# The attention stage of a fused two-layer decode step: query rows swapped ahead of the keys' copies, scores between two half units, the samples' softmax and products placed at other steps

### What does this kernel compute?

```python
q, k, v = qkv_proj(h, w_qkv, b_qkv, pos)          # 16 query heads, 4 KV heads of 64; partial rotary
scores = einsum('bnqkgd,bnskd->bnkgqs', qb, kw) * HEAD_DIM ** -0.5   # blocks of 128, own and previous block
scores = where(mask, scores, -inf)
probs = sink_softmax(scores, sink)                # exp(s - m) / (sum + exp(sink - m))
o = einsum('bnkgqs,bnskd->bnqkgd', probs, vw) ; return o @ w_o, ...
# the samples: one query each against 128 cached rows and their own new row, same softmax
```

### What does the change do?

Four edits, all in `stage_attention`.

1. SP issues partner(0) and partner(1) ahead of keys(0) instead of behind it. They no longer land in `part`, which the keys' own rotary still uses, but in the first slot of the score buffer `S`, which GpSimd zeroes with a third memset; they have semaphores of their own (`s_early`). partner(3) moves ahead of weights(2). GpSimd's first sink copy, which writes into that slot, waits until the two units have been rotated.
2. The first five units use four banks: unit 4 shares `acc` with unit 0. TensorE issues U(4, 0) ahead of the key rows and S(0), and U(4, 1) between S(0) and S(1). S(1) waits for eviction 3 instead of eviction 4. ScalarE issues eviction 4, with its `high(2)`, ahead of exps(0) instead of behind it.
3. In a step with two half units TensorE issues the first half, V(n - 1), S(n + 2), the second half, T(n).
4. The last part of the samples' softmax moves ahead of normal(29) on VectorE, its use on TensorE and ScalarE to step 29, and the two calls of `sample_values` to steps 30 and 31.

```diff
...
         flat = lambda x: x[:].rearrange("p a b -> p (a b)")
-        banks = [acc[:]] + [flat(pS[i])[:, 512 * j:512 * j + 512] for i in range(2) for j in range(2)]
+        banks = [acc[:]] + [flat(pS[i])[:, 512 * j:512 * j + 512] for i, j in ((0, 0), (0, 1), (1, 0))]
         tb = [pT[:, 2 * i:2 * i + 2].rearrange("p g j c -> p (g j) c") for i in range(2)]
...
         s_part, s_cs, s_in, s_kd, s_zero, s_r, s_rot = [sem("part0"), sem("part1")], sem("cs"), sem("in"), [sem("kd0"), sem("kd1")], sem("zero"), sem("r"), sem("rot")
+        s_early = [sem(f"early{i}") for i in range(2)]
         s_third = [sem(f"third{i}") for i in range(3)]
...
+        def partners(q):
+
+            return S[:, 0].rearrange("p g c -> p (g c)")[:, q * TT:(q + 1) * TT] if q < 2 else part[:, third[q % 3]]
+
+        def landing(q):
+
+            return (s_early[q], 64) if q < 2 else (s_third[q % 3], 64 * ((q - 2) // 3 + 1))
+
         def thirds_for(n):
...
                 sp.wait_ge(s_q, q + 1)
-                sp.wait_ge(s_rot, max(q, 1))
-                swap(part[:, third[q % 3]], query(q), s_third[q % 3])
+                if q < 2:
+                    sp.wait_ge(s_zero, 3)
+                else:
+                    sp.wait_ge(s_rot, q if q >= 5 else 1)
+                swap(partners(q), query(q), landing(q)[0])
...
             sp.dma_start(sinks[:], io["at_sink"].to_broadcast([128, HEADS])).then_inc(s_in, 16)
-            keys(0)
             partner(0)
             partner(1)
+            keys(0)
             partner(2)
+            partner(3)
             weights(2)
-            partner(3)
             weights(3)
...
         def _(pool):
-            for x in parts:
+            for x in parts + [S[:, 0].rearrange("p g c -> p (g c)")]:
                 pool.memset(x, 0.0).then_inc(s_zero, 1)
...
             pool.wait_ge(s_in, 32)
+            pool.wait_ge(s_rot, 4)
             sink(0)
-            pool.wait_ge(s_rot, 2)
             for i in range(2):
...
                     pe.wait_ge(s_low, p - 1)
-                if half == 0 and q >= FIRST:
-                    pe.wait_ge(s_q, q if q > FIRST else 1)
-                out = banks[q if q < FIRST else 0][:, 0:TT]
+                if half == 0 and q >= FIRST - 1:
+                    pe.wait_ge(s_q, q if q >= FIRST else 1)
+                out = banks[q if q < FIRST - 1 else 0][:, 0:TT]
                 for b in range(DB // 2 * half, DB // 2 * half + DB // 2):
...
                 if n < 2:
-                    pe.wait_ge(s_q, 3 + 2 * n)
+                    pe.wait_ge(s_q, 3 + n)
                 pe.wait_ge(s_rot, 2 + thirds_for(n))
...
                 unit(q, 1)
+            unit(FIRST - 1, 0)
             k_rows()
             scores(0)
-            unit(FIRST - 1, 0)
             unit(FIRST - 1, 1)
...
                     turn_caches(t)
-                for q, half in halves:
+                for q, half in halves[:1]:
                     unit(q, half)
...
                     scores(n + 2)
-                if n == STEPS - 1:
-                    sample_values(0)
+                if n >= STEPS - 2:
+                    sample_values(n - STEPS + 2)
                 if k == LAST and 1 <= t <= 4:
...
                     scores(n + 2)
+                for q, half in halves[1:]:
+                    unit(q, half)
                 if (k, t) == (LAST, 4):
...
                     pe.transpose(acc[:, 0:WIN], ST[:], ident).then_inc(s_R, 1)
-                if (k, t) == (LAST, 6):
+                if (k, t) == (LAST, 5):
                     pe.wait_ge(s_P1, 2)
...
                 turn(n)
-            sample_values(1)
             values(STEPS - 1)
...
                 p, t = unit_of(q)
-                bank = banks[q if q < FIRST else 0]
+                bank = banks[q if q < FIRST - 1 else 0]
                 act.wait_ge(s_done, q + 1)
...
             act.activation(ksrow, rows[0:DEC, 512:768], ACT.Copy).then_inc(s_kev, 1)
+            evict(FIRST - 1)
             exps(0)
-            evict(FIRST - 1)
             for n in range(STEPS):
...
                     act.activation(ST[:], pST, ACT.Copy).then_inc(s_ST, 1)
-                if (k, t) == (LAST, 6):
+                if (k, t) == (LAST, 5):
                     act.wait_ge(s_PT1, 1)
...
             def rope_query(q):
-                dve.wait_ge(s_third[q % 3], 64 * (q // 3 + 1))
-                rope(query(q), part[:, third[q % 3]], third[unit_of(q)[1]], 2 + q)
+                dve.wait_ge(*landing(q))
+                rope(query(q), partners(q), third[unit_of(q)[1]], 2 + q)
...
                     masked(n + 1)
+                if (k, t) == (LAST, 5):
+                    dve.wait_ge(s_e1, 2)
+                    ch.link(dve.tensor_tensor(den1[:], den1[:], es1[:], ALU.add))
+                    ch.link(dve.reciprocal(den1[:], den1[:]))
+                    dve.tensor_scalar(R[:], R[:], den1[:], None, ALU.mult).then_inc(s_P1, 1)
+                    dve.wait_ge(s_P1, 1)
+                    dve.tensor_scalar(diag[:], ident, R[:, WIN:WIN + 1], None, ALU.mult).then_inc(s_P1, 1)
                 normal(n)
...
                     ch.link(dve.tensor_scalar(nm1[:], mx1[:], -1.0, None, ALU.mult))
-                if (k, t) == (LAST, 5):
-                    dve.wait_ge(s_e1, 2)
-                    ch.link(dve.tensor_tensor(den1[:], den1[:], es1[:], ALU.add))
-                    ch.link(dve.reciprocal(den1[:], den1[:]))
-                    dve.tensor_scalar(R[:], R[:], den1[:], None, ALU.mult).then_inc(s_P1, 1)
-                    dve.wait_ge(s_P1, 1)
-                    dve.tensor_scalar(diag[:], ident, R[:, WIN:WIN + 1], None, ALU.mult).then_inc(s_P1, 1)
             dve.wait_ge(s_o1, 2)
...
             dve.wait_ge(s_vs, 2)

```

### What did one profiled run look like?

The page is one execution under the profiler, slowest core; times in us unless marked ns, Lnnn a source line. Parts: engine busy times, 40 slices in busy tenths (PEclk is TensorE's granted clock), DMA queues, the critical chain, the costliest instruction groups (busy, mean ns, idle before and its releaser), DMA issues. The chain is left out here.

```text
span 2757.1 us, 52825 instructions
## 1 busy us (share of the span) xinstructions
PE 2586.7 (94%) x21466; PEld 2432.2 (88%) x21466; DVE 1454.8 (53%) x2782; ACT 1123.4 (41%) x2250; POOL 892.7 (32%) x719
## 2 busy tenths in 40 slices
PE   4989989989789999999999999998988999999998
PEld 2769888878678999999999998887988999999997
DVE  6358787246677211212212253876686666565665
ACT  5447632325454311302202343666465444434334
POOL 1122211147720222112222312112168874445442
PEclk7999999999889999999999999999999999999999
DMA  8878777798771222222222322213222331111112
GB/s 333 332 261 262 234 243 244 215 199 202 196 242 37 92 92 70 91 92 77 92 78 84 93 77 58 69 40 91 66 62 83 92 92 50 47 51 51 51 47 78
DMA packets 383641, 342.28 MB, mean 124 GB/s; under 512 B 116152, under 2 KB 353148, under 8 KB 376462
## 3 DMA queue, kind: packets, MB, share of 16 engines
q1 hardware_dynamic: 352508, 298.37, 35.3%
q10 hardware_dynamic: 25458, 21.57, 2.7%
q0 software_dynamic: 5440, 19.00, 1.9%
HBM read 258.75 MB, written 78.78 MB: 122 GB/s over the span
## 5 line engine op out<-in xcount | busy, mean ns | idle before, releaser
L1400 PE MATMUL t_acc<-t_area,wH 128*128 128x258 f32 (+1 forms) x1552 | 465.8, 300 | 16.6 <-DVE shared L1818 5.3
L1401 PE MATMUL t_acc<-t_area,wH 128*128 128x258 f32 (+1 forms) x1552 | 460.3, 297 | 0.0
L1402 PE MATMUL t_acc<-t_area,wL 128*128 128x258 f32 (+1 forms) x1552 | 460.0, 296 | 0.0
L554 POOL TENSOR_TENSOR wL<-raw,wH 128x1024 fp32r<-128x1024 f32 x62 | 148.8, 2401 | 712.3 <-ACT wH L677 712.3
L1400 PEld LDWEIGHTS t_acc<-t_area,wH 128*128 128x128 f32 x1552 | 295.6, 190 | 23.4 <-issue 11.9
L1401 PEld LDWEIGHTS t_acc<-t_area,wH 128*128 128x128 f32 x1552 | 295.8, 191 | 0.2
L1402 PEld LDWEIGHTS t_acc<-t_area,wL 128*128 128x128 f32 x1552 | 295.5, 190 | 0.1
L1693 DVE SCALAR_TENSOR_TENSOR X<-t_acc,mod,X 128x258 f32<-128x258 f32 (+4 forms) x456 | 237.1, 531 | 105.6 <-PE t_acc L1402 75.0
L575 PE MATMUL t_acc<-twoH,wH 128*128 128x344 f32 x768 | 249.5, 325 | 6.3 <-DVE twoL L897 5.3
L1355 POOL TENSOR_TENSOR wL<-raw,wH 128x512 fp32r<-128x512 f32 x126 | 169.5, 1351 | 258.6 <-ACT wH L1531 257.5
L577 PE MATMUL t_acc<-twoH,wL 128*128 128x344 f32 x768 | 246.3, 321 | 0.0
(11 more groups left out here) (559 smaller groups left out, 6657.3 us busy)
## 6 DMA issues: line engine op xcount, KB each, us to landing
ada_ring<-in_ada_w SPq DMA_DIRECT2D x24, 1024.0 KB, 9.1
shared<-in_ada_w SPq DMA_DIRECT2D x24, 1024.0 KB, 6.3
raw<-in_mlp_up SPq DMA_DIRECT2D x84, 256.0 KB, 2.9
t_plain<-in_mlp_down SPq DMA_DIRECT2D x84, 256.0 KB
raw<-in_mlp_down SPq DMA_DIRECT2D x32, 512.0 KB, 4.2
raw<-in_mlp_up SPq DMA_DIRECT2D x30, 512.0 KB, 4.2
kvrb_hx<-hx_saved ACTq DMA_DIRECT2D x16, 516.5 KB, 4.4
kvr_work<-scr_L SPq DMA_DIRECT2D x16, 516.0 KB, 6.0
```

The lines of the kernel that those rows point to most:

```text
L554: pool.tensor_tensor(low, raw_of(w), high.bitcast(F32), ALU.subtract).then_inc(s_low, 1)
L1400: pe.matmul(out, high, h, start=begin, stop=False, skip_group_check=True)
L1401: pe.matmul(out, high, l, start=False, stop=False, skip_group_check=True)
L1402: return pe.matmul(out, low, h, start=False, stop=end, skip_group_check=True)
```

### How fast was the old version?

| | |
|---|---|
| median of 3 runs | 2765.29 us (2763.38 to 2769.98) |
| profiled execution | 2759.18 us, of which the span is 2757.1 us |
| attention stage in the trace | from about 1688 to 1909 us, 221 us |
| TensorE busy in the whole span | 2586.7 us, 94% |
| VectorE, ScalarE, GpSimd busy | 1454.8, 1123.4, 892.7 us |

### Did it help?

Run time stayed within half a per cent, up by 0.26%.

The changed kernel takes 2771.55 us (median of 20 runs, 2765.09 to 2778.34) against 2762.42 for the kernel before (20 runs beside it, 2756.21 to 2772.71). The ratio is 1.0026, 95% interval 1.0015 to 1.0037, so 7.2 us more, between 4.1 and 10.2: clear of zero, and no change by the bound of 0.3%, beyond which the interval reaches. The time lies just inside the forecast's range of 2758 to 2772, but the forecast's sum said +1.1. Its first profiled execution took 2777.95 us, with a span of 2774.9, at the upper end of the 20.

The account below looks back on a forecast made before the run. TensorE was the engine to follow, with gains only at the two ends. Terms -2.7 + 0.2 + 1.3 + 0.1 + 1.3 + 1.5 - 0.6 = +1.1 us on the 2765.29 median gave 2766 us, no change, range 2758 to 2772.

Parts of the forecast that it names:

- slower: Rival, chance 0.16: single bank and late rotary set the pace, full delay at every transition; +7.2 us, 2772 us.
- Front: Start to step 5: T(0) 4.9 us earlier, 2.2 lost again by U(8, 0), leaving 2.7 us earlier.
- clock rival: Front: TensorE's idle time around T(0) brings back the half clock, costing under 1 us; no separate chance given.
- The forecast's sentence on the Trainium skill (ScalarE: Activation LUTs, What ACT_TABLE_LOAD costs): Front: 1.38 us of drain beside the table load would make T(0) 3.5 earlier, the whole sum 1.4 us worse.
- Steps 6 to 9 and 14 to 17: Single-half steps follow steps of two: the later landing is not covered, 1.3 us later each, bounds 0.8 and 1.7.
- Steps 9 to 11: T(11)'s rows queue behind the 1 MB cache copy, so a later issue costs only 0.1 us, bounds 0 and 1.7.
- the other outcome by the Trainium skill (DMA: Bandwidth & Descriptors, Queues, rings and completion order): Steps 9 to 11: if completion is not FIFO for an issuing engine, the sum is 1.6 us worse.
- Restart of a half unit: Steps of two halves: the eviction hidden only by T leaves 0.1 at 12 places; 0.2 us taken, bounds 0 and 1.2.
- None in steps 17 to 23: Expected profile: no brackets in steps 17 to 23; wrong if T and U show brackets in steps 18 to 23.
- Steps 23 to 25: T(25) waits on the last rotary, part of the 2.2 hidden by a cache load: 1.5 us later, bounds 1.0 and 2.2.
- End: Moved `sample_values` fills two waits, T(29) about 0.9 later, V(31) waits for its copy: 0.6 us earlier, bounds 0 and 1.2.
- The clock, no term: Tail: nothing in the sum; low clock at the end named only with the slower rival, for the tenth beyond the range.

Follow-up runs that it names:

- e11_fill_tail: Changed kernel plus useless matmuls in four tail waits (12 before T(25), 8 before step 29's samples' products, 4 before T(29), 6 before V(31)); ratio to kernel before 0.9994.
- e5_fill: Changed kernel plus 12 useless matmuls of a unit's shape ahead of the wait before T(25) only; ratio to the kernel before 1.0029.
- e6_pairs: Changed kernel with the second half unit behind the scores only where the next step has two half units too; ratio to the kernel before 1.0006.
- e1_front: Kernel before plus the front edits alone, half units kept together and the samples' work at its old place; ratio to the kernel before 0.9989.
- e13_front_again: The front edits alone on the kernel before, run once more on another chip; ratio to the kernel before 0.9985.

### Why was the prediction right, and where not?

**Right for part of the reason.** The time held because the terms are small against 0.3%, and in part by luck. The forecast counts from 2765.29, the median of three runs; from 2762.42, the median of 20, the same sum gives 2763.5 and the same range ends at 2769, below the 2771.55 measured. The +7.2 is the number of the rival *slower*, but not its sum: that had 7.3 for the four changes from two halves to one, 1.2 for the bank's turns and -1.3 for the front, and the profile shows 1.29 + 0.17 + 0.88 + 1.73 = 4.1, no bracket at the bank from U(18, 0) on, and -2.1. The rest came from a term that the forecast had too small, the start of a divided unit, and from one that it had not at all, the low clock of the tail.

- *Front, -2.7 forecast, -2.1 measured.* The chain (weights, `high(2)`, table load, exps(0)) was right link by link. What failed is the first link: SP issued weights(2) at 1715.82 - 3.30 = 1712.5, not 1711.0. The term is SP's cost of a partner: partner(2) and (3) took 6.39 together for 2 x 2.64, the first two 5.50. Landing in 4.1 was as in the earlier trace rows. So T(0) was 3.3 to 3.7 earlier. The clock rival's "under 1 us" held here: with 3.4 us at half clock T(1) lost 1.8 against T(0), in e11_fill_tail with 6.8 us 3.0, in e5_fill with none at this place 1.3, and T(8) is at -1.79, -1.80 and -1.77. The forecast's sentence on the Trainium skill (ScalarE: Activation LUTs, What ACT_TABLE_LOAD costs) gave 3.5 earlier; the number agrees by luck and the reason does not: the load starts 0.02 after `high(2)` ends and the first Exp 0.02 after the load, so there are no 1.38 us of drain here.
- *Steps 6 to 9 and 14 to 17, +1.3 and +1.3 forecast.* T(9) lost 1.29 against T(8), T(17) lost 0.88 against T(16): the mechanism and the waiter as forecast, the second too large, inside its bounds of 0.8 and 1.7.
- *Steps 9 to 11, +0.1 forecast.* T(10) lost 0.31 against T(9): it waits 0.19 for normal(10), which takes 2.67 instead of 1.22 beside GpSimd's weight difference. T(11) gained 0.13 back, so +0.17. The shared queue does cover it: partner(11) was issued at 1779.19 - 3.30 = 1775.9, 1.1 later than before, and its rows landed at 1780.6, 0.3 earlier, 8.55 behind the cache copy's issue for 8.35 before. Of the other outcome by the Trainium skill (DMA: Bandwidth & Descriptors, Queues, rings and completion order), 1.6 worse, nothing shows.
- *Restart of a half unit, +0.2 forecast for all, bounds 0 and 1.2.* This is the mis-sized term at full clock: about 0.15 for each split step, +0.87 from T(17) to T(23) and 0.64 in steps 5, 6 and 12 to 14, 1.5 in all. I had priced the eviction behind T and forgotten that the extra start costs by itself, though the earlier trace rows had the 0.40 of a first matmul. "None in steps 17 to 23" was right for brackets behind U(17, 0) and wrong for cost: a start leaves no bracket.
- *Steps 23 to 25, +1.5 forecast, bounds 1.0 and 2.2.* +1.73: 1.04 up to T(24), 0.88 of it the wait for the cache's load, which I had not named, then 0.69 in T(25).
- *End, -0.6 forecast.* At full clock V(31) moved by 2.75 - 3.58 = -0.8 from T(25) to the end, with T(29) 0.92 later, as forecast. Right, but only in the filled kernel.
- *The clock, no term.* In the six other profiles with the samples' new end V(31) came 0.70, 2.32, 2.98, 5.46, 7.48 and 12.46 later against T(25), with 3.5, 6.7, 9.3, 14.7, 19.5 and 31.6 us at half clock between them; in the filled one -0.83, with none. Each less the -0.83, over its half clock, gives 0.41 to 0.47: some 0.43 us lost for each us at half clock. With the old end it is less regular: 0.12 us for 3.3, 1.07 for 3.4, 6.22 for 14.3 and 6.42 for 17.8. The step of the forecast that failed here priced each wait of TensorE in the tail at its own length and left the low clock to a mishap beyond the range. At the front that was right, since VectorE sets the pace there; in the tail, by the price of 0.43 (0.50 if it set the pace all the time), it is mostly TensorE.

**The sum closes** within the noise when the clock is taken from all runs, each of which lists its mean granted clock over the whole program. Twice what it lacks to 1.00, times the span, gives 170.3 us at half clock in the changed kernel (20 runs, 167 to 173), 169 in its 12 runs on another chip, 157.5 in the kernel before (35 runs beside those, 154 to 161) and 145.2 in e11_fill_tail (12 runs, 140 to 151). The changed kernel's 12.8 more are 5.5 us at 0.43. With +2.75 at full clock that is +8.2, for +7.2 measured. The filled one has 12.2 less than before, -5.2, so -2.5 in all, for -1.7 measured (2763.0 x 0.0006). The price itself is an estimate from the tail: over all 280 runs on record, compared within each kernel and chip, a span is longer by 0.30 us for each us at half clock (0.27 to 0.33). By that price the two sums are +6.6 and -0.9, inside the measured intervals as well. That the 12.8 lie in the tail is shown only by the profiles there, 31.6 and 9.3 against 0.

**What stays open.** Which of the two edits costs the clock is not settled. The samples' move alone has 169 us (163 to 175) for 158, so it seems enough; but the whole change without the split has it too and shows 158 (154 to 162). The late halves alone show 161; e6_pairs and e5_fill, in which T(25) hardly waits, still 166 and 165. What is shown is that filling all four waits keeps the clock up, and that filling the first alone does not. The kernel before with filling has 152 us for 159, worth 2 to 3 us, which its time neither shows nor excludes. Nor do the runs show why a clock that falls in one execution stays up in the next: e1_front and e13_front_again are one kernel, with 3.3 and 17.8 us in their profiles.

### What carries over to other kernels?

Where TensorE stands in several waits of 1 to 2 us close together, reckon with a low clock behind them, in some executions if not in all, and try matmuls that serve nothing in those waits before moving the work. Work put later in a step is nearly free only while the next step has the same shape: list the places where the shape changes and pay the delay at each. And a unit cut in two pays its start twice, without any wait to be seen.

### What did the runs show of the hardware that was not expected?

- GpSimd's weight difference held VectorE up: 2.73 for 0.69 and 2.61 for 0.52 beside it, each lasting until it had ended. It does so in the other kernels too, wherever a difference falls on a normal(n): normal(9), (10), (17) and (18) take 3.24, 2.67, 2.84 and 2.68 in the changed kernel's first profile, where late units have moved the differences, and 1.99, 1.22, 1.96 and 1.22 in the kernel before, where 1.22 is the usual length. The Trainium skill (GPSIMD Engine Reference, Specifications) names VectorE and GpSimd's shared way to the SBUF, for instructions with two SBUF inputs; these have two, and the rows agree.
- Matmuls without a use, 30 of them, made the changed kernel about 9 us faster (4 to 14), by the clock of those around them: 145 us at half clock in the mean of 12 runs, for 170.
